# The shift of the first post-norm on GpSimd for ten of twelve token tiles

## The edit

For tiles 0 to 9 of the first layer VectorE's `second` ends after the multiplication by `lng`, which raises a label `x1g` of its own. GpSimd waits for that label and adds `lnb` in place, and its semaphore now stands for `x1`. Tiles 10 and 11, and the second layer, are as before. In GpSimd's program the ten additions stand before the weight loads that wait for the last projection.

```diff
@@ VectorE, outp(l)
         def second(tt):
             z, s = K.z[tt % 3], tt % 3
             q.wait_ge("zn", l, tt)
-            e.tensor_tensor(out=z, in0=z, in1=K.lng[l], op=ALU.mult).then_inc(*q.up())
+            e.tensor_tensor(out=z, in0=z, in1=K.lng[l], op=ALU.mult).then_inc(*q.up("x1g", l, tt))
+            if l == 0 and tt < 10:
+                return
             q.wait_own()
             e.tensor_tensor(out=z, in0=z, in1=K.lnb[l], op=ALU.add).then_inc(*q.up("x1", l, tt))
             if l == 0 and tt >= 10:
@@ GpSimd, pool_program
             load(("wuo", 0), dr["win_o"][0], 8, 512, ("fu", 1, 1, 2))
+    q.wait_ge("lnb", 0)
+    for tt in range(10):
+        q.wait_ge("x1g", 0, tt)
+        e.tensor_tensor(out=K.z[tt % 3], in0=K.z[tt % 3], in1=K.lnb[0], op=ALU.add).then_inc(*q.up("x1", 0, tt))
     q.wait_ge("om", 0, 11)
     q.wait_ge("xres", 0, 11)
```

## The program it belongs to

```python
def _ln(x):
    mu = jnp.mean(xf, axis=-1, keepdims=True)
    var = jnp.mean(jnp.square(xf - mu), axis=-1, keepdims=True)
    return (xf - mu) * lax.rsqrt(var + LN_EPS)

def _post_norm(x, gate, out, ln_g_l, ln_b_l):
    z = ALPHA * x.astype(F32) + gate * out.astype(F32)
    return (_ln(z) * ln_g_l.astype(F32) + ln_b_l.astype(F32)).astype(x.dtype)

# first layer
    out = jnp.concatenate([y_a.astype(x.dtype), y_b], axis=-1) @ pe['w_out']
    return _post_norm(x, gate, out, ln_g_l, ln_b_l), k, v, hf_re, hf_im
# second layer
    h = (_ln(x) * (1.0 + scale) + shift).astype(x.dtype)
    u, z = jnp.split(h @ w_in, 2, axis=-1)
```

## The kernel as it stood

| What | Before |
|---|---|
| Time, median of 3 runs | 1741.64 us (1739.68 to 1748.26) |
| Profiled execution: its time | 1738.97 us |
| Profiled execution: span of the slowest core | 1737.4 us |
| Spans of the 8 cores | 1725.1 to 1737.4 us |
| PE, DVE, ACT, POOL busy over the span | 80%, 61%, 45%, 5% |
| Ten-microsecond stretch from 1140 us: PE, DVE, ACT, POOL busy | 10.00, 8.96, 7.23, 0.00 us |
| Granted TensorE clock in that stretch | 1.00 (2.4 GHz) |
| Stretch from 1180 us: PE, DVE, ACT busy; clock | 1.79, 2.13, 7.44 us; 0.50 (1.2 GHz) |
| L1568, first step of `first`: first of the stage starts at | 1084.94 us |
| L1580, the step that the change moves: 24 times, each | 1224 to 1226 ns |
| First matmul of the second layer (L691) | 1188.21 us |

### Profiler output for the unedited kernel

How to read it: one execution, slowest core, us unless ns; L and a number is a source line. 1 busy time by engine, 2 the same in 40 slices (tenths; PEclk the granted TensorE clock), 3 DMA queues, 4 the chain that set the end, 5 groups by cost and what they waited for, 6 DMA issues and landing times.

```text
span 1737.4 us, 26020 instructions; the slowest of 8 cores (1725.1 to 1737.4 us)
## 1 busy us (share of the span) xinstructions
PE 1384.7 (80%) x8800; PEld 746.0 (43%) x8800; DVE 1056.3 (61%) x1778; ACT 785.0 (45%) x1398; POOL 89.7 (5%) x127
## 2 busy tenths in 40 slices
PE   0179997887799769567777776985999899999996
PEld 0055553333444454345555443442444444444442
DVE  5569896986487646788888884882222311111197
ACT  3524433322433574788888883574333211111121
POOL 0000000000220011001111100000000000000000
PEclk9989998888899899899999997997999999999998
DMA  7762518355994488822222221354111106213133
GB/s 155 186 98 100 122 67 188 112 163 155 285 221 143 129 230 183 145 46 65 65 65 65 65 59 49 122 141 105 33 21 23 48 24 115 45 35 73 37 133 121
DMA packets 89441, 184.06 MB, mean 106 GB/s; under 512 B 22872, under 2 KB 51416, under 8 KB 82656
## 3 DMA queue, kind: packets, MB, share of 16 engines
q1 hardware_dynamic: 65744, 120.59, 21.7%
q0 software_dynamic: 23568, 61.82, 21.4%
HBM read 181.92 MB, written 59.10 MB: 139 GB/s over the span
## 4 chain that ended last, share of the span: by engine, by line
PE 41%; DVE 26%; ACT 11%; issue 11%; DMA 6%; SPq 4%; DVEq 1%; ACTq 0%; POOL 0%; POOLq 0%
PE m_ps L776 10%; ACT m_X L1022 5%; PE m_ps L691 5%; PE m_ps L765 5%; PE m_ps L728 3%; PE m_ps L394 3%; DVE m_X L1330 3%; DVE m_q L1423 2%; ACT m_Y L816 2%; PE m_ps L579 2%; DVE m_stats L1189 2%; DVE m_nmx L1473 2%; PE m_ps L672 2%; DVE m_X L1578 2%; DVE m_X L1571 1%
## 5 line engine op out<-in xcount | busy, mean ns | idle before, releaser
L816 ACT ACTIVATE m_Y<-m_ps 128x512 bf16<-128x512 f32 (+6 forms) x395 | 226.3, 604 | 191.0 <-PE m_ps L691 67.5
L1473 DVE TENSOR_REDUCE m_nmx<-m_ps 128x1 f32<-128x1280 f32 x128 | 190.1, 1486 | 19.9 <-PE m_ps L579 19.1
L1022 ACT ACTIVATE m_X<-m_ps,m_nmx 128x1280 bf16<-128x1280 f32 x128 | 170.0, 1328 | 26.4 <-DVE m_nmx L1473 21.4
L776 PE MATMUL m_ps<-m_X,m_wr 128*128 128x512 bf16 x768 | 175.3, 382 | 2.5 <-DMA m_X<-m_U 2.5
L1639 DVE SCALAR_TENSOR_TENSOR m_Y<-m_ps,m_bfno,m_X 128x512 bf16<-128x512 f32 x48 | 36.1, 751 | 216.6 <-PE m_ps L776 216.6
L1330 DVE TENSOR_TENSOR m_X<-m_Y 128x1024 f32<-128x1024 f32 x128 | 151.1, 1222 | 17.2 <-DMA s_opQ<-m_X 10.6
L579 PE MATMUL m_ps<-m_X 128*128 128x512 bf16 (+1 forms) x384 | 92.7, 350 | 64.0 <-ACT m_X L1022 61.4
L816 ACT ACTIVATE m_X<-m_ps 128x512 f32<-128x512 f32 (+4 forms) x160 | 69.2, 446 | 138.4 <-PE m_ps L520 50.0
L1139 ACT ACTIVATE m_X<-m_ps 128x512 f32<-128x512 f32 x48 | 28.7, 597 | 218.5 <-PE m_ps L765 218.5
L776 PEld LDWEIGHTS m_ps<-m_X,m_wr 128*128 128x128 bf16 x768 | 75.5, 98 | 94.6 <-issue 5.3
L691 PE MATMUL m_ps<-m_H,m_wr 128*128 128x512 bf16 x384 | 88.1, 391 | 19.0 <-ACT m_H L836 17.2
(11 more groups left out here) (226 smaller groups left out, 2392.2 us busy)
## 6 DMA issues: line engine op xcount, KB each, us to landing
m_X<-xin SPq DMA_DIRECT2D x24, 512.0 KB, 4.4
m_wr<-wmod POOLq DMA_DIRECT2D x12, 1024.0 KB, 15.3
m_wr<-win_e POOLq DMA_DIRECT2D x12, 1024.0 KB, 15.8
s_opW<-m_Y SPq DMA_DIRECT2D x16, 512.0 KB, 3.3
s_opQ<-m_X SPq DMA_DIRECT2D x32, 256.0 KB, 3.9
m_Y<-s_opW SPq DMA_DIRECT2D x16, 512.0 KB, 8.5
m_wr<-win_o POOLq DMA_DIRECT2D x8, 1024.0 KB, 16.7
m_wr<-wfno POOLq DMA_DIRECT2D x8, 1024.0 KB, 10.0
```

Source lines behind the costliest of these rows:

```text
L776: mm = e.matmul(K.bank(b), lhsT=wf[:, kt, (ot % 2) * 128:(ot % 2 + 1) * 128], rhs=K.mixedT[:, kt, ts], start=(kt == 0), stop=(kt == 15))
L816: e.activation(out=out, in_=in_, func=AF.Copy, scale=scale).then_inc(*q.up(*label))
L1022: e.activation(out=K.Pm[i % 2][m], in_=K.bank(3 * m, 3)[:, 0:1280], func=AF.Exp, bias=K.nmx[:, c:c + 1], scale=1.0, accum_out=K.Z[:, h % 2 ...
L1473: e.reduce_max(out=K.nmx[:, c:c + 1], in_=K.bank(3 * m, 3)[:, 0:1280], axis=AX.X, negate=True).then_inc(*q.up("nm", i, m))
```

## Forecast, written ahead of the run

A loop of VectorE and ScalarE, 7.63 us a turn, was taken to set the pace. Savings of 0.2 to 0.7 us over ten turns gave 2 to 7 us, leaned to 3: forecast 1739 us, range 1733 to 1754.

## Timing with the edit

The edit cost 0.54% of the run time.

The changed kernel took 1749.78 us (median of 6 runs, 1747.05 to 1756.9) against 1740.42 us of the kernel before (6 runs): a ratio of 1.0054 with a 95% interval of 1.0029 to 1.0079. It is slower by some 9 us. The profiled execution took 1749.63 us, its slowest core 1748.1 us.

A forecast was written before the change was run, and what follows sets the result against it.

The forecast's parts named there:

- the pace is set by a loop of VectorE and ScalarE: First layer's tile loop: one turn takes 7.63 us; ScalarE's statistics pass, 2.91 us after the multiplication, must end before the next.
- The price of the addition on GpSimd: The moved addition of 1,024 elements a partition, judged from a memset at 0.85 ns an element: 0.9 to 2.6 us.
- the dear half: The costlier part of the range for GpSimd's addition, towards 2.6 us; leaning there gave a gain of 3 us.
- The dear bound: GpSimd's addition at 2.6 us, if two reads and a write take turns; a turn then saves 0.2 us.
- the statistics pass could start about 2.7 us after the multiplication: ScalarE's pass L1060 in each turn, after GpSimd's 2.6 us and a semaphore, where it started at 2.91 us before.
- The way to the other side: VectorE's product L1196, with two SBUF operands, is held until GpSimd ends: turn about 8.7 us, time 1752 us; chance 40%.
- The case without the hold: VectorE's product L1196 runs beside GpSimd's addition unheld; a turn saves 0.2 to 0.7 us, ten turns 2 to 7.

## Afterwards

### Why the prediction was wrong

The main cause: the kernel became slower because, in each of ten turns (one turn of VectorE's loop for each tile), GpSimd's addition (2.34 us) holds a tiny VectorE product (one number a partition) that starts 0.04 us after it and reads two tensors from SBUF. The product grew from 0.16 to 2.33 us, stands ahead of ScalarE's normalisation and statistics pass, and lengthened the turn from 7.63 to 8.47 us. With that product written with one tensor input and a per-partition scalar it took 0.21 us, the turn 7.33 us, and the kernel a ratio of 0.9965 (0.9934 to 0.9996) to the one before, where the changed kernel has 1.0054 (1.0029 to 1.0079). The same form of the product in the kernel before won nothing (1.0016, 0.9997 to 1.0036). With the product only moved ahead of the multiplication, and GpSimd's work as long as ever, the ratio was 1.0006 (0.9985 to 1.0028).

- That the pace is set by a loop of VectorE and ScalarE, through the start of the statistics pass: right. In the changed kernel this start moved from 2.91 to 3.75 us after the multiplication, by 0.84 us, and so did the turn. With the one-tensor product it moved by -0.32 and the turn by -0.30; with half of GpSimd's addition by -0.24 (2.67 us) and -0.23. Only the way from this start to the next multiplication has to stay as it is: with the product moved ahead of the multiplication the start moved by -0.31 us and the turn by +0.07, as that way had grown from 3.50 to 3.88 us.
- The price of the addition on GpSimd, put between 0.9 and 2.6 us and leaned to the dear half: right, 2.34 us against 1.23 on VectorE. The dear bound took two reads and a write in turns at a memset's 0.85 ns an element; no run shows that the addition works so.
- That the statistics pass could start about 2.7 us after the multiplication, so that a turn saves 0.2 to 0.7 us and the whole about 3: this is the step that failed. It counted GpSimd's length as a wait of the statistics pass alone and let VectorE's product run beside it. The pass started 3.75 us after the multiplication, since it had to wait for GpSimd, then for the held product, then for ScalarE's normalisation of the next tile. Where the hold was taken away the step held: the pass started 2.59 us after the multiplication, and the stage ran 78.7 to 79.2 us from its first to its last tile, 3.6 to 4.1 us less than before (82.8). About 1.2 us of that was lost again between the last tile and the second layer's first matmul, which the prediction did not count.
- The way to the other side named the product, the hold to GpSimd's end, a turn of about 8.7 us and a time of 1752 us, with a chance of 40%. This is what happened, a little milder: 8.47 us and 1749.78 us. The case without the hold was taken as the likelier. The kernel before showed that the product has two SBUF inputs and starts 0.18 us after the end of the addition that was to go. It could not show which of the two would start first: in nine turns of ten GpSimd's record starts only 0.02 to 0.04 us ahead of the product's.
- The forecast of 1739 us was thus on the wrong side by 10.8 us; the range of 1733 to 1754 us held the time. The forecast had ten turns shorter by about 0.3 us each. They were longer by 0.84 us, 8.4 us in all; from its first to its last tile the stage grew by 8.1 us, and the way on to the second layer's first matmul by 0.5 us.

The Trainium skill, "SBUF — State Buffer", section "Who interferes with whom", says that a VectorE instruction with two SBUF inputs contends with a GpSimd instruction that reads SBUF, and that whichever issues first holds the pair of ports that the two engines share for its whole length. Beside the addition the trace agrees: the held product ended 0.03 us after GpSimd, and VectorE instructions with one SBUF tensor ran through at 0.21 us and 1.22 us. By that rule the hold was to be forecast if GpSimd came first, and that was a matter of some 0.04 us.

The reason given for only 40%, that nothing in the trace shows the two engines at once, does not hold for the whole trace. Seven times in an earlier stage of the kernel before, GpSimd takes a power of 12 elements a partition while VectorE works beside it (slowest core; start us, length us, what):

```profile
761.81 2.30 POOL L1770 TENSOR_TENSOR m_rs<-m_var,m_mhalf 128x12 f32<-128x12 f32 x1 [55.43 <-DVE m_var L1517]
...
763.46 0.22 DVE L1493 SCALAR_TENSOR_TENSOR m_cmb<-m_Z,m_nlam,m_rz 128x1 f32<-128x1 f32 x1
```

```profile
L1493 DVE SCALAR_TENSOR_TENSOR m_cmb<-m_Z,m_nlam,m_rz x64: 219/220/222, 709.2 to 1052.1; 128x1 f32<-128x1 f32 x64
```

L1493 reads two tensors from SBUF and one scalar a partition, and it has the form of the held product. It starts 1.65 us into GpSimd's record and takes the same 0.22 us as in all its 64 executions. So not every GpSimd instruction holds such a VectorE instruction to its end, and these rows, read alone, would have spoken against the hold. The power reads two tensors from SBUF, so by the rule of the Trainium skill above L1493 would have waited; as far as GpSimd's record shows its length, it did not, and the measurement decides. Whether the power's reads were over by then or it differs in another way, no run shows.

"GPSIMD Engine Reference" in the Trainium skill, section "Elementwise — side-by-side cycle accounting", has 4,497 ns for an addition of 2,048 float32 elements a partition. The trace is in line with it: 2.35 us for 1,024 and 1.26 us for 512.

### What to carry to other kernels

Before work moves from VectorE to GpSimd, mark every VectorE instruction in its shadow that has two SBUF tensor inputs, the one-element ones too: beside an addition of 1,024 elements each can take GpSimd's whole length. If one stands ahead of the critical engine, give it one tensor input and a per-partition scalar, or order it ahead of the instruction that releases GpSimd; both took the loss away here. A shorter VectorE turn is worth only what the chain through the other engines lets go: with the 1.23 us addition off VectorE and the product not held, the turn fell by 0.30 us.

### What the runs showed of the hardware that was not expected

- The hold does not depend on how little the held instruction reads: one element a partition took 2.33 us beside GpSimd's 2.34 and 1.25 us beside 1.26.
- A per-partition scalar read from SBUF did not count as a second tensor input: the same product in that form took 0.21 us in GpSimd's shadow, the 0.21 us that it took with GpSimd idle.
- The held side lost time, GpSimd hardly any: its addition took 2.36 us with the large residual step held (2.32 us and not 1.23, product moved ahead) and 2.34 us with only the tiny product held.
- GpSimd's power of 12 elements a partition, 2.29 us long, did not hold a product of two SBUF tensors: it took 0.22 us inside it, as elsewhere.
- Of two large VectorE steps beside the addition, which differ in form and in where their inputs lie, the one with a PSUM and an SBUF tensor took 1.22 us, the one with two SBUF tensors 1.83 us with 0.75 us of the addition left, and 2.32 us with 1.24 us left.
